# Moving norm products, affines and one root between the mixed jobs of a bidirectional recurrent layer

## The edit

For blocks 5 to 7 each affine is issued one job behind its product. The products of blocks 5 and 6 start one job later: their roots stand behind jobs 24 and 31, and the first products move from jobs 25 and 32 to 26 and 33; some later ones move by a job as well, and the last products stay at 30 and 37. Block 7: its squares are spread over jobs 34 to 39 (34 to 38 before), its root moves from behind job 38 to behind job 40, a long one, and its products go from jobs 39 to 45 to jobs 42 to 45, two to a job. Its last affine moves from job 45 to job 46. The amount of work is the same.

```diff
@@ -125,10 +125,11 @@
         sq_jobs = {1: [4, 4, 4, 4, 5, 5, 5, 5], 2: [8, 8, 9, 9, 10, 10, 11, 11], 3: [12, 12, 13, 13, 14, 14, 15, 15], 4: [18, 18, 18, 18, 19, 19, 19, 19],
-                   5: [21, 21, 22, 22, 23, 23, 24, 24], 6: [26, 27, 28, 28, 29, 30, 31, 31], 7: [34, 34, 35, 36, 36, 37, 37, 38]}
-        rs_job = {p: sq_jobs[p][KD - 1] + 1 for p in sq_jobs}
+                   5: [21, 21, 22, 22, 23, 23, 24, 24], 6: [26, 27, 28, 28, 29, 30, 31, 31], 7: [34, 35, 35, 36, 37, 38, 38, 39]}
+        rs_job = {p: 41 if p == NPREP - 1 else sq_jobs[p][KD - 1] + 1 for p in sq_jobs}
         ma_jobs = {1: [6, 6, 6, 6, 6, 6, 7, 7], 2: [12, 12, 13, 13, 14, 14, 15, 15], 3: [16, 16, 17, 17, 18, 18, 19, 19], 4: [20, 20, 21, 21, 22, 22, 23, 23],
-                   5: [25, 25, 26, 27, 28, 28, 29, 30], 6: [32, 33, 34, 34, 35, 36, 37, 37], 7: [39, 40, 41, 42, 43, 43, 44, 45]}
+                   5: [26, 26, 27, 28, 28, 29, 29, 30], 6: [33, 33, 34, 34, 35, 36, 36, 37], 7: [42, 42, 43, 43, 44, 44, 45, 45]}
+        af_jobs = {p: [n + (p >= 5) for n in ma_jobs[p]] for p in ma_jobs}
@@ -395,7 +396,7 @@
-                for p, j in at_job(ma_jobs, n):
+                for p, j in at_job(af_jobs, n):
                     affine(p, j)
                 for p in rs_job:
                     if rs_job[p] == n + 1:
```

## The computation

```python
h  = rmsnorm(x, norm_w) * (1.0 + scale) + shift          # scale, shift, gate from silu(c) @ w_ada
hc = rmsnorm(ctx, norm_w) * (1.0 + scale_c) + shift_c
p, pc = h @ w_in, hc @ w_in[:, :HG_COLS]
# 8 recurrent heads: f = lb + (1 - lb) * sigmoid(z), k = 1 - f
# S_t = diag(f_t) S_{t-1} + k_t v_t^T,  o_t = S_t^T q_t, in both directions
_, s_f, s_b = bidir_scan(context, from zero)
o, _, _ = bidir_scan(q, kf, kb, v, gf, gb, s_f, s_b)
y_hg = rmsnorm_per_head(o) * silu(gate)
y_cv = bg * conv3(cg * h2) * silu(gate2)                  # 8 column groups of a short convolution
x = x + gate * (concatenate([y_hg, y_cv]) @ w_out)
return rmsnorm(x, final_norm_w)
```

## The kernel as it stood

| | |
|---|---|
| time, median of 3 runs | 929.39 us (929.07 to 929.49) |
| profiled execution | 930.98 us |
| its span, slowest core (cores: 923.0 to 929.9) | 929.9 us |
| PE busy | 873.3 us (94%) |
| weight loads (PEld) busy | 512.8 us (55%) |
| DVE busy | 668.9 us (72%) |
| ACT busy | 543.4 us (58%) |
| POOL busy | 376.9 us (41%) |
| projections of the first stage, L317, 512 tokens, x230 | 62.7 us, mean 396 ns |
| projections of the first stage, L327, x1024 | 63.7 us, mean 221 ns |

### Its profile

One profiled execution on the slowest core, in us unless ns is written; L12 is line 12 of the kernel. 1 busy time (PEld: TensorE's weight loads), 2 busy tenths in 40 slices (PEclk: granted clock), 3 DMA queues, 4 the chain that ended last, 5 costly groups with the idle time before them and its releaser, 6 DMA issues.

```text
span 929.9 us, 21848 instructions; the slowest of 8 cores (923.0 to 929.9 us)
## 1 busy us (share of the span) xinstructions
PE 873.3 (94%) x6439; PEld 512.8 (55%) x6548; DVE 668.9 (72%) x1274; ACT 543.4 (58%) x918; POOL 376.9 (41%) x563
## 2 busy tenths in 40 slices
PE   6887999878989999999999999999999999999996
PEld 3764667665645555555555555555555555544443
DVE  0765888777796888888777777777777777655534
ACT  4326688876676566666656666666666656422222
POOL 1121333222334355355455455455455445343442
PEclk9999999999999999999999999999999999999998
DMA  8798569531311143143153143143143334435342
GB/s 250 227 174 205 156 146 202 121 92 48 137 41 68 23 75 53 24 74 53 24 75 53 24 75 53 24 74 53 24 75 53 69 63 78 129 98 163 137 159 113
DMA packets 62997, 87.99 MB, mean 95 GB/s; under 512 B 37537, under 2 KB 37537, under 8 KB 61857
## 3 DMA queue, kind: packets, MB, share of 16 engines
q1 hardware_dynamic: 48066, 57.22, 21.2%
q0 software_dynamic: 14816, 29.36, 19.2%
HBM read 99.15 MB, written 8.39 MB: 116 GB/s over the span
## 4 chain that ended last, share of the span: by engine, by line
PE 65%; DMA 7%; ACT 7%; issue 7%; DVE 6%; POOL 6%; SPq 1%; DVEq 0%; ACTq 0%; POOLq 0%
PE pb L703 45%; PE pb L710 6%; PE pb L327 4%; DMA s_wpa<-w_pa 4%; PE pb L317 4%; DMA s_wzb<-w_ss 3%; POOL s_wh L1401 3%; ACT s_hT_own L988 2%; PE pb L744 1%; POOL s_hT_own L1401 1%; DVE s_Ep L456 1%; POOL s_fp L528 1%; PE pb L280 1%; DVE s_xt L408 1%; DVE s_wh L1227 1%
## 5 line engine op out<-in xcount | busy, mean ns | idle before, releaser
L703 PE MATMUL pb<-s_hT_own,s_wh 128*128 128x512 bf16 x994 | 234.8, 379 | 4.5 <-DVE s_u L1199 1.8
L703 PE MATMUL pb<-s_hT_own,s_wc 128*128 128x512 bf16 x1017 | 235.6, 379 | 2.0
L703 PEld LDWEIGHTS pb<-s_hT_own,s_wc 128*128 128x128 bf16 x1024 | 98.4, 98 | 110.1 <-issue 2.0
L703 PEld LDWEIGHTS pb<-s_hT_own,s_wh 128*128 128x128 bf16 x1024 | 97.4, 98 | 110.2 <-issue 4.3
L1347 POOL TENSOR_TENSOR s_ymixT<-s_acc,s_cgt 128x512 bf16<-128x512 f32 x32 | 40.7, 1273 | 209.0 <-DVE s_acc L1170 209.0
L528 POOL TENSOR_SCALAR s_fp<-s_sgp,s_noml 128x512 f32<-128x512 f32 (+1 forms) x48 | 42.2, 880 | 141.2 <-ACT s_sgp L389 131.3
L937 ACT ACTIVATE s_sg<-pb 128x512 f32<-128x512 f32 x64 | 38.2, 597 | 88.3 <-PE pb L703 88.3
L924 ACT ACT_TABLE_LOAD x32 | 41.1, 1283 | 67.8 <-PE pb L703 67.7
L317 PE MATMUL pb<-s_hTp,s_wpa 128*128 128x512 bf16 x230 | 62.7, 396 | 9.7 <-ACT s_hTp L364 3.5
L1067 DVE SCALAR_TENSOR_TENSOR s_UG<-s_UG,s_rG,pb 128x128 f32<-128x128 f32 x120 | 41.6, 346 | 40.1 <-POOL s_SpG L1335 27.1
L1053 DVE SCALAR_TENSOR_TENSOR s_UF<-s_UF,s_rF,pb 128x128 f32<-128x128 f32 x120 | 41.7, 347 | 38.3 <-POOL s_SpF L1322 21.2
(11 more groups left out here) (185 smaller groups left out, 1679.7 us busy)
## 6 DMA issues: line engine op xcount, KB each, us to landing
s_wh<-w_hd POOLq DMA_DIRECT2D x8, 1280.0 KB, 9.9
s_xt<-x_pre SPq DMA_DIRECT2D x16, 512.0 KB, 10.5
s_wc<-w_cv POOLq DMA_DIRECT2D x8, 1024.0 KB, 8.7
s_xt<-x_own SPq DMA_DIRECT2D x16, 512.0 KB, 4.3
s_hT_own<-x_res SPq DMA_DIRECT2D x11, 512.0 KB, 3.7
out<-s_wc SPq DMA_DIRECT2D x10, 512.0 KB, 2.8
s_ymixT<-w_ga SPq DMA_DIRECT2D x8, 512.0 KB, 6.1
s_wpa<-w_pa POOLq DMA_DIRECT2D x7, 512.0 KB, 21.0
```

The source lines that it names most:

```text
L703: mm = e.matmul(bank[:, :], lhsT=w[:, j, :], rhs=hT_own[:, b, j, :], start=(j == 0), stop=(j == KD - 1))
```

## A guess before measuring

PE was taken to lose time to waits, for squares and copied keys, in some 60 of the 929 us before the main stage. 4.3 us taken back less about 0.9 given back made 3.4: 926.0 us, range 923.3 to 929.0.

## Timing with the edit

Change in run time: +0.3%.

The changed kernel takes 932.43 us (median of 8 runs, 930.98 to 934.09), the kernel before 929.44 us beside it. The ratio is 1.003, 95% interval 1.002 to 1.004: the change costs about 0.3%, where 926.0 us was forecast. The profiled execution took 932.82 us. A few disturbed executions of some kernels are left out of every ratio.

What follows compares the result with a forecast made beforehand.

Steps and rivals of the forecast that it cites:

- two triples lose 3.4 and 2.8 us to waits: Before the main stage, triples (one long, two short jobs) take 11.57, 8.18, 11.00 us; the middle shows PE's own work.
- its product is there when ScalarE comes to it: Alternating jobs: a later affine ends ScalarE's 13.0 us of product waits; at most 9.6 us of waits reaches PE.
- I take 4.3 us back: Gain in the two bad triples before the main stage: about two thirds of their 6.2 us above the good one.
- the sum: Whole kernel: 4.3 us taken back less about 0.9 us given back is 3.4 us, giving 926.0 us.
- the give-back of 0.9 us: Ahead of the main stage: last block's products and affines packed two to a job, last affines later, cost about 0.9 us.
- The way to the other side: Packed tail and later root stall ahead of main stage, over 3 us against 1.5 gained: 931.0 us; chance of slower 0.10.

## Review

### Why the prediction was wrong

The main cause: the last block's new order costs more than the rest of the change saves, in two places. Two squares of it were moved so that TensorE waits for them (one to a backward job, one more to the short job ahead of it), which makes one triple of jobs 1.87 us longer. And its products, packed two to a job into the last jobs, hold up VectorE's copies of the keys, on which TensorE waits and after which it runs slowly; with that the stretch ahead of the main stage is 2.13 us longer. With that block's squares alone put back the kernel went from 1.0030 to 1.0004 of the kernel before; with its squares, root and products put back, to 0.9994; with all of that block undone and the changes of the other two blocks kept, to 0.9992.

- **"The change acts where long and short jobs alternate; two triples lose 3.4 and 2.8 us to waits."** Right as a place and a size. The waits were there and were in part removed: the triple of long job 34 went from 11.73 to 10.70 us on the mean core, that of job 40 from 10.62 to 8.95. The long job behind the last block's root, whose eight matmuls took 3.1 to 3.6 us on six cores and were slow on a seventh, ran at full pace afterwards on all eight (1.89 us).
- **"With the affine one job behind, its product is there when ScalarE comes to it."** Right as to ScalarE: its wait for products, 13.0 us in 11 waits before, is gone on every core, and so is VectorE's wait for the roots (2.4 us in two). But the step from there to TensorE failed in part. On core 1 TensorE waited 2.0 us less for squares, 5.5 us for copied keys as against 5.4, and 3.0 us for sigmoids behind the two roots, which it had not done before. What that part of the change is worth was small: with only the other two blocks changed the stretch from the first short job to the main stage was 69.22 us against 70.28; with the last block's affines one job behind as well it was 68.60. That is 1.7 us in all, and the whole kernel showed no clear gain from it (0.9994, 0.9983 to 1.0005).
- **"I take 4.3 us back."** Too high: the two triples gave 1.03 and 1.67 us, and 0.27 came back just ahead of them, 3.0 together. The later root and products, not the affines, made the second one; taking both back cost that triple 2.01 us, taking the affines back nothing (8.95). Part of the gain was undone by the clock. After the root of the block ahead (behind long job 31) PE now waits 1.83 us in one piece, and on two or three of the eight cores, in every kernel with the changed affines of that block, the next projections ran slowly and that triple took 11.5 to 11.7 us in place of 10.2 to 10.7.
- **The step that failed: the sum had no term for the squares.** The diff moved one square from job 36 to 39 and one from 37 to 38, and the prediction did not speak of them. It took the triple of job 37, 8.18 us, for the one that shows PE's own work, which it stayed before only because no square stood in its backward job. After the change it took 10.05 us on every core. With no square at job 39 it took 8.70, with all squares at their old jobs 8.18.
- **The other failed step: the give-back of 0.9 us for the packed tail and the last affines.** It measured 2.13 us ahead of the main stage and 0.54 us behind it. The 2.13 us are net: before, that stretch held the slow long job and took 13.92 us on the mean core, but 12.92 on the one core where the job ran at full pace, and against that the new tail (16.05) costs 3.1 us. With four of the packed products cut to an eighth of their columns the stretch fell from 16.05 to 13.71 us, on all cores alike; with the affines put back it was 16.25 us, so they had no part in it. The 0.54 us are another matter. TensorE waits for copied keys 2.41 us behind the first matmul of the main stage, where before the same outer product started after 1.83 us without a wait (core 3):

```profile
247.34 0.27 PE L271 MATMUL pb<-s_vt,s_kts 128*128 128x128 bf16 x2 [0.53 <-DVE s_kts L440]
```

  With the four products cut the stretch from the main stage to the end stayed at 686.72 us (686.80 in the changed kernel), with the affines put back it fell to 686.44 (686.26 before). So about two thirds of it came with the late affines. Two of them stand ahead of the last job's sigmoid on ScalarE (core 1 of the changed kernel):

```profile
237.42 1.51 ACT L365 ACTIVATE s_hT_own<-s_xt,s_modsb,s_gvec 128x512 bf16<-128x512 f32 x2
238.83 0.37 ACT L390 ACTIVATE s_sgp<-pb 128x256 f32<-128x256 f32 x1
```

- **The way to the other side** ("a new stall ahead of the main stage, over 3 us against 1.5 gained, 931.0 us") named the packed tail but not the squares. It was given one chance in ten. Its stall of over 3 us is near the 3.1 us that the tail costs against a stretch at full pace; that the total comes near it, 932.4 us, is in part owed to the squares, which it did not have.

The sum as measured, on the mean core, each term the difference of a stretch with all that happens in it: 0.27 + 1.03 + 1.67 gained; 1.87 + 2.13 in the stage lost, and 0.54 behind it, with 0.25 of small losses in the triples of jobs 28 and 31 (0.29 lost and 0.03 gained). That is a loss of 1.8 us. The medians differ by 3.0, and the interval of the ratio begins at 1.9. What is left, about 1 us, is open. The time is that of the slowest core, and the cores where the clock fell at job 34 (1.3 us longer there) were among the slow ones of the profiled execution. The start of the first short job, ahead of which only the first products have moved, also lay 0.9 us later on the mean core of that execution (170.4 against 169.5 us); in those of the six other kernels it lay between 167.9 and 170.0, so it differs from one execution to the next by more than that.

On the price of the root, the Trainium skill ("ScalarE: Activation LUTs", What ACT_TABLE_LOAD costs) gives 1283 ns for a load and 2.66 us for a whole switch with its drain. The load agrees to the nanosecond with the 1283 ns of this trace. The drain shows nowhere here. The root in ACT's timeline on core 3 of the changed kernel, up to the next sigmoid:

```profile
224.34 1.28 ACT L350 ACT_TABLE_LOAD   x1
...
225.63 0.60 ACT L350 ACTIVATE s_gate_bc<-pb 128x512 f32<-128x512 f32 x1
...
226.32 0.63 ACT L352 ACTIVATE s_gate_bc<-s_gate_bc 128x512 f32<-128x512 f32 x1
...
226.97 1.28 ACT L390 ACT_TABLE_LOAD   x1
...
228.26 0.38 ACT L390 ACTIVATE s_sgp<-pb 128x256 f32<-128x256 f32 x1
```

From the first load to the sigmoid it is 3.92 us: two loads, two activations of 0.6 us and little else. The measurement decides.

### What to carry to other kernels

Ask of every small operation that moves what stands ahead of it in its engine's queue and what the waiting engine has to do meanwhile: a square of 0.6 us on ScalarE cost TensorE 1.35 us more in a backward job, where nothing covers it, than in the long one two jobs ahead. A wait that goes away on another engine (13.0 us of ScalarE's here) is worth only what the bottleneck waits less, and that is read from its own waits. A stretch that loses nothing before a change is the one to check first, as it has no slack to take new work. When a step is put off (a root), its followers are packed against the next deadline, and there they stand ahead of the copies that feed the bottleneck; a better order would keep the early root and squares and move the affines alone. That gave the shortest stage here, 68.60 us, though the whole kernel was no faster than before beyond the noise (0.9994, 0.9983 to 1.0005).

### What the runs showed of the hardware

TensorE's granted clock fell to its lower level after waits that look alike in the rows, on some cores and not on others, and this moved single stretches by 1 to 1.5 us. After the same wait of 1.83 us for the same sigmoid core 3 ran eight matmuls in 3.33 us (granted clock 0.56 from 198.0 to 201.5 us), while core 1 ran them at full pace (1.00 from 193.0 to 196.5 us):

```profile
193.18 1.89 PE L318 MATMUL pb<-s_hTp,s_wpa 128*128 128x512 bf16 x8 [1.83 <-ACT s_sgp L390]
```

With block 7 undone the stretch behind job 43 was 12.92 or 12.93 us on four cores and 13.9 to 14.3 us on the other four, where the first eight matmuls of job 43 took 2.9 to 3.5 us in place of 1.89. The Trainium skill ("TensorE: Matmul & The Clock Gate", The HAM clock gate) describes a gate between 1.2 and 2.4 GHz that follows how busy the array has been; the rows agree, with 1.91 against 1.04 us for the same eight matmuls after a wait of 2.27 and one of 1.34 us. So the packed products were paid twice, once as a wait and once as the slower matmuls behind it.
